# Moving the 32 modulation row products from VectorE to GpSimd and ScalarE in a single-core RWKV / PEER layer

## The chip, the cores and the metric

The kernel runs on one core of one Trainium2 chip. The core has five engines with an instruction queue each: TensorE (PE, with its weight loads PEld), VectorE (DVE), ScalarE (ACT), GpSimd (POOL) and SyncE (SP), which issues most of the transfers. They are held together by semaphores alone. The metric is the device time of one execution in microseconds (us), as a median over runs; lower is better. Start times in rows count from the start of the profiled span.

## The reference, cut to what matters

The layer modulates 512 latent tokens and 256 context tokens, projects them, mixes them in time, and ends in a layer of experts. The change concerns the modulation alone:

```python
def ada_split(cond, w_mod, b_mod):
    m = jax.nn.silu(cond) @ w_mod + b_mod
    return jnp.split(m, 6, axis=-1)

sh1, sc1, gt1, sh2, sc2, gt2 = [t[:, None, :] for t in ada_split(c, w_mod[l], b_mod[l])]
hx = rms_norm(x, g_pre_mix[l]) * (1.0 + sc1) + sh1
...
x = x + gt1 * rms_norm(mix_x, g_post_mix[l])
hx2 = rms_norm(x, g_pre_ffn[l]) * (1.0 + sc2) + sh2
x = x + gt2 * rms_norm(peer_ffn(hx2, ...), g_post_ffn[l])
```

`cond` has 1024 elements and `w_mod` 1024 x 6144. The first two of the six vectors are needed at once and are made by matrix products before the stage in question. The other four (gt1, sh2, sc2, gt2) are 4 x 1024 dot products of length 1024, needed only after the projection: 32 groups of 128, one row of `w_mod` transposed per partition.

## The kernel before, in words

The program is a row of stages (front, projection, pools, invert, scan, mix, experts) with a barrier of all engines between them. The change lies in the projection, `project`. There the work is cut into eight pairs of heads, j = 0 to 7, after three small tiles. A pair has three tiles of 128 columns, in the order k, r, v; tile n = 3j+3, 3j+4, 3j+5. Every engine walks the pairs in an order that is written out by hand, one instruction stream per engine, and all waits are semaphores.

For each tile, SP loads the weights (`weights`), ScalarE rounds them to the high part (`high`), VectorE subtracts to get the low part (`low`), TensorE makes the product as three passes over hi and lo parts (`product`), ScalarE copies it out of PSUM scaled (`scaled`), and VectorE adds the neighbouring tokens (`shift`).

TensorE's order in pair j is: product k, `lora` 0 (decay), product r, then, after waits on ScalarE's square of k and on its four tanh pieces (`decays`), the norm product, the gate product and the bonus product of the pair before; then product v, and `lora` 1 (rate).

ScalarE's order in pair j is: wait until VectorE has ended `addition` of pair j-2; `scaled` k, `high`, four exponentials of pair j-1 (`exps`), `squared`, `decays` (four tanh pieces, two affine passes), `scaled` r, `high`, `gate`, `rnorm` (which waits for VectorE's `bounded`), `scaled` v, `high`, `rates`, `turned`.

VectorE's order in pair j is: `shift` k, `low`, `unit`, `keys`, `queries` of pair j-1, `summed` (two scans), `shift` r, `low`, `bounded`, `bonus` and `keys_out` of pair j-1, `shift` v, `low`, `removal` and `addition` of pair j-1. In four places between these stands `dot(m)`, m = 4j to 4j+3: one instruction that multiplies a 128 x 1024 row block `wt` by `silu`, halves it and sums it into one column of `mc`. `columns`, in the last round, waits for all 32.

The row blocks lie in three buffers, `wt[:, m % 3, :]`. SP loads block m (`row_weights(m)`) once `dot(m - 3)` is done, and its queue is in order: behind the four row loads of a pair stand weight loads and the stores of `rec`. The conditioning vector itself has a tile of its own, `cond`, which also takes the unused elementwise output of the dot products. GpSimd only clears four small tiles at the start of the stage.

Of the kernel before, what the change touches and what calls it, by code (L numbers as in the profile page):

```python
# [16 lines left out]
ALU = mybir.AluOpType  # L17
ACT = mybir.ActivationFunctionType
AX = mybir.AxisListType

P = 128
D = 1024
# [334 lines left out]
def project(nc, sb, sem, g):  # L357
    gv, ident, blk, bank, record, rows_dram = (g[k] for k in ("gv", "ident", "blk", "bank", "record", "rows_dram"))
    tokens = ((g["hc_hi"], g["hc_lo"]), (g["hx_hi"], g["hx_lo"]))
    NM, MR = 4 * KT, 3  # L360
# [4 lines left out]
    with ExitStack() as st:  # L365
# [19 lines left out]
        cm = sb(st, "cm", [P, NC, CHUNK])  # L385
        rec = sb(st, "rec", [P, RC_N])
        wt = sb(st, "wt", [P, MR, D])
        cond = sb(st, "cond", [P, D])
        silu = sb(st, "silu", [P, D])
        mc = sb(st, "mod_dots", [P, NM])  # L390
        colv = sb(st, "colv", [P, 4, KT])
        rw = sb(st, "rw", [NM, P])
        s_wt = [sem(st, f"row_weights{k}_loaded") for k in range(MR)]
        s_cb, s_cth, s_si, s_dot, s_cv, s_ct, s_rw, s_rst = (sem(st, n) for n in (
            "cond_loaded", "cond_tanh", "cond_ready", "mod_dot", "columns_scaled", "mod_columns_turned", "rows_copied", "rows_stored"))
        chunks = lambda a: a.rearrange("p (c s) -> p c s", s=CHUNK)
        rr = rec[:, RC_R:RC_A].rearrange("p (d c s) -> p d c s", d=NDIR, c=NC - CC)
        ra, rk, rb = (rec[:, o:o + NDIR * T].rearrange("p (d c s) -> p d c s", d=NDIR, c=NC)
# [43 lines left out]
        with nc.Block() as block:  # L442
            @block.sync
            def _(sp):
# [19 lines left out]
                def row_weights(m):  # L464
                    if m >= NM:
                        return
                    if m >= MR:
                        sp.wait_ge(s_dot, m - MR + 1)
                    sp.dma_start(wt[:, m % MR, :], g["wrow_in"][m]).then_inc(s_wt[m % MR], 16)

                sp.dma_start(cond[:, :], g["c_in"].broadcast_to((P, D))).then_inc(s_cb, 16)
                sp.dma_start(pva[:, :, :], g["pvec_in"].rearrange("j p v -> p j v")).then_inc(s_pv, 16)
                lora_weights(0)
                lora_weights(1)
                for n in range(3, 8):
                    weights(n)
                for m in range(MR):
                    row_weights(m)
                for j in range(NPAIR + 1):
                    if j + 1 < NPAIR:  # L480
# [39 lines left out]
            @block.gpsimd  # L520
            def _(pool):
                pool.memset(ex[:, :, :, 0:1], 1.0).then_inc(s_c, 1)
                pool.memset(hc[:, :], -0.5 * DECAY_C).then_inc(s_c, 1)
                pool.memset(cm[:, :, :], 1.0).then_inc(s_c, 1)
                pool.wait_ge(s_c, 3)
                pool.memset(cm[:, :, 0:1], 0.0).then_inc(s_c, 1)

            @block.scalar
            def _(act):
# [21 lines left out]
                def squared(j):  # L551
                    act.wait_ge(s_zs, 3 * j + 4)
                    if j:
                        act.wait_ge(s_n2, j)
                    act.activation(ksq[:, :], zs[:, j % 2, 1, :], ACT.Square, scale=col(j, KK)).then_inc(s_sq, 1)

                def decays(j):
                    act.wait_ge(s_l0, j + 1)
                    if j:
                        act.wait_ge(s_ex, 4 * j)  # L560
                    for d in range(NDIR):
                        for (a, m), b in zip(SEG, (bank[4 + 2 * d], bank[5 + 2 * d])):
                            act.activation(dl[:, d, a:a + m], b[:, 0:m], ACT.Tanh, bias=col(j, HW + d), scale=0.5).then_inc(s_lt, 1)
                    for d in range(NDIR):
                        act.wait_ge(s_lt, 4 * j + 2 * d + 2)
                        act.activation(dl[:, d, :], dl[:, d, :], ACT.Identity, bias=hc[:, 0:1], scale=-0.5 * DECAY_C).then_inc(s_af, 1)
# [13 lines left out]
                def rates(j):  # L580
# [5 lines left out]
                    for d in range(NDIR):  # L586
                        act.wait_ge(s_at, 4 * j + 2 * d + 2)
                        if j:
                            act.wait_ge(s_k, 2 * j)
                        act.activation(kf[:, d, :], al[:, j % 2, d, :], ACT.Identity, bias=col(j, OKA),  # L590
                                       scale=col(j, HKA)).then_inc(s_kf, 1)

                def turned(j):
                    act.wait_ge(s_zs, 3 * j + 6)
                    for a, m in SEG:
                        act.activation(vd[:, 1, a:a + m], vd[:, 0, a:a + m][:, ::-1], ACT.Copy).then_inc(s_vr, 1)
# [1 line left out]
                high(0)  # L598
                high(1)
                act.wait_ge(s_cb, 16)  # L600
                act.activation(silu[:, :], cond[:, :], ACT.Tanh, scale=0.5).then_inc(s_cth, 1)
                act.wait_ge(s_vec, 1)
                for n in range(3):
                    scaled(n)
# [12 lines left out]
                for j in range(NPAIR):  # L617
                    if j >= 2:
                        act.wait_ge(s_b, 2 * (j - 1))
                    scaled(3 * j + 3)  # L620
                    high(3 * j + 5)
                    if j:
                        exps(j - 1)
                    squared(j)
                    decays(j)
                    scaled(3 * j + 4)
                    high(3 * j + 6)
                    gate(j)
                    rnorm(j)
                    if j:  # L630
                        act.wait_ge(s_bo, j)
                        act.wait_ge(s_st["v"], 16 * j)
                    scaled(3 * j + 5)
                    high(3 * j + 7)
                    rates(j)
                    turned(j)
                exps(NPAIR - 1)
                act.wait_ge(s_ct, 1)
                act.activation(rw[:, :], bank[6][0:NM, 0:P], ACT.Copy).then_inc(s_rw, 1)
# [2 lines left out]
            def _(dve):  # L642
# [100 lines left out]
                        dve.scalar_tensor_tensor(rb[:, d, :, :], chunks(al[:, j % 2, d, :]), 0.5, chunks(ei[:, d, :]), ALU.mult,  # L743
                                                 ALU.mult).then_inc(s_b, 1)

                def dot(m):
                    if m >= NM:
                        return
                    dve.wait_ge(s_wt[m % MR], 16 * (m // MR) + 16)
                    if m:  # L750
                        dve.wait_ge(s_dot, m)
                    dve.scalar_tensor_tensor(cond[:, :], wt[:, m % MR, :], 0.5, silu[:, :], ALU.mult, ALU.mult,
                                             accum_out=mc[:, m:m + 1]).then_inc(s_dot, 1)

                def columns():
                    dve.wait_ge(s_dot, NM)
                    for v, q in enumerate((0, 2, 1, 3)):
# [13 lines left out]
                for dst, src, m, o in ((HMU, slice(PV_MU, PV_MU + 3), 0.5, 0.0), (OMU, slice(PV_MU, PV_MU + 3), -1.0, 1.0),  # L771
                                       (HW, slice(PV_W0, PV_W0 + 4), 0.5, 0.0), (HKA, slice(PV_KA, PV_KA + 1), 0.5, 0.0),
                                       (OKA, slice(PV_KA, PV_KA + 1), -0.5, 1.0), (HRK, slice(PV_RK, PV_RK + 1), 0.5, 0.0)):
                    n = src.stop - src.start
# [1 line left out]
                ch(dve.tensor_copy(vva[:, :, KK:KK + 1], pva[:, :, PV_KK:PV_KK + 1]))  # L776
                dve.sem_inc(s_vec, 1)
                dve.wait_ge(s_cth, 1)
                dve.scalar_tensor_tensor(silu[:, :], silu[:, :], 1.0, cond[:, :], ALU.add, ALU.mult).then_inc(s_si, 1)
                dve.wait_ge(s_si, 1)  # L780
                dve.wait_ge(s_c, 4)
                for n in range(3):
# [4 lines left out]
                for j in range(NPAIR + 1):  # L787
                    if j < NPAIR:
                        shift(3 * j + 3)
                        low(3 * j + 5)  # L790
                    dot(4 * j)
                    if j:
                        unit(j - 1)
                        keys(j - 1)
                        queries(j - 1)
                    dot(4 * j + 1)
                    if j < NPAIR:
                        summed(j)
                        shift(3 * j + 4)
                        low(3 * j + 6)  # L800
                        bounded(j)
                    dot(4 * j + 2)
                    if j:
                        bonus(j - 1)
                        keys_out(j - 1)
                    if j < NPAIR:
                        shift(3 * j + 5)
                        low(3 * j + 7)
                    dot(4 * j + 3)
                    if j == NPAIR:  # L810
                        columns()
                    if j:
                        removal(j - 1)
                        addition(j - 1)
# [1912 lines left out]
```

## Time and profile before

| | |
|---|---|
| median of 3 runs | 2539.57 us (2539.25 to 2540.54) |
| the profiled execution | 2535.24 us, of which the span is 2533.4 us |
| the projection | from about 49 us to about 355 us of the span |
| busy share of the span | PE 79%, DVE 66%, ACT 34%, POOL 27% |
| mean granted TensorE clock | 0.92 of full speed |

The shares are averages over stages with different limits: the experts, over 1,300 us long, are kept by transfers, so the projection has to be read by itself, by windows and timelines of that stage. A busy TensorE is not one at its peak, since its matmuls overlap.

### The profile page before, as it was taken

The numbers are of one execution on the slowest core, as the hardware profiler recorded it, in microseconds if no ns is written. First come the engines' busy times: TensorE is split into PE (matmuls) and PEld (weight loads), VectorE is DVE, ScalarE is ACT, GpSimd is POOL, SyncE is SP. The second block draws the span as 40 slices with busy tenths as digits, with TensorE's granted clock in tenths as the row PEclk, the third lists the DMA queues.
The fourth block names the chain that finished last, engine by engine and source line by source line (L and its number), as shares of the span: only waits on it lengthen the run. The fifth ranks groups of instructions, "written<-read, shape, count | busy, mean of one in ns | idle before, by whom it ended". The sixth has DMA issues, their size and how long they took to land.

```text
span 2533.4 us, 40846 instructions
## 1 busy us (share of the span) xinstructions
PE 2013.9 (79%) x16281; PEld 1230.6 (49%) x16281; DVE 1661.4 (66%) x3506; ACT 853.6 (34%) x1682; POOL 680.0 (27%) x577
## 2 busy tenths in 40 slices
PE   5999947888678788887899887777777777778877
PEld 3766635666667776575455432333333333333332
DVE  4699964687034344554776777777777777777764
ACT  4666633465434343223223222222222121212121
POOL 0000020000112121002344445444444444444441
PEclk8999978988689999898999999999989999988999
DMA  6477653523443231436999999999999999999995
GB/s 240 155 254 250 224 204 143 186 72 117 176 166 140 104 137 45 169 117 242 421 420 415 383 420 416 420 421 419 421 419 421 420 421 419 421 420 421 421 421 214
DMA packets 136029, 742.01 MB, mean 293 GB/s; under 512 B 17920, under 2 KB 25120, under 8 KB 69280
## 3 DMA queue, kind: packets, MB, share of 16 engines
q0 software_dynamic: 73728, 536.90, 51.1%
q1 hardware_dynamic: 60960, 200.41, 21.8%
q8 instruction: 128, 2.10, 0.3%
q10 hardware_dynamic: 1152, 2.10, 0.2%
q14 instruction: 61, 0.50, 0.1%
HBM read 683.67 MB, written 55.69 MB: 292 GB/s over the span
## 4 chain that ended last, share of the span: by engine, by line
DMA 30%; PE 15%; DVE 4%; issue 3%; ACT 2%; POOL 0%; DVEq 0%; ACTq 0%
DMA uv<-in_uv_in,ic 30%; PE bank L2654 13%; DVE junk L2539 2%; DMA scores_dram<-later 1%; PE bank L92 1%; PE bank L94 1%; PE bank L93 1%; ACT dg L2451 1%; PE bank L2635 1%; POOL uv L2374 0%; DVE wql L2503 0%; ACT ge L2446 0%; ACT L2446 0%; DVE gc_ L2544 0%; ACT L2291 0%
## 5 line engine op out<-in xcount | busy, mean ns | idle before, releaser
L2654 PE MATMUL bank<-uv,dg 128*128 128x512 f32 x1664 | 816.1, 648 | 212.2 <-ACT dg L2451 212.1
L2654 PEld LDWEIGHTS bank<-uv,dg 128*128 128x128 f32 x1664 | 335.4, 206 | 682.8 <-issue 404.3
L2374 POOL DMA_INDIRECT uv<-in_uv_in,ic x416 | 478.2, 1150 | 627.8 <-PE bank L2654 556.5
L2539 DVE SCALAR_TENSOR_TENSOR junk<-uv,gr 128x1024 f32<-128x1024 f32 x416 | 510.1, 1226 | 185.7 <-DMA uv<-in_uv_in,ic 158.1
L2446 ACT ACTIVATE ge<-dt_ 128x4 f32<-128x4 f32 (+1 forms) x130 | 26.7, 205 | 945.1 <-DVE junk L2539 945.0
L2654 PE MATMUL bank<-uvx,dg 128*128 128x512 f32 x384 | 185.7, 641 | 52.5 <-ACT dg L2451 52.5
L2451 ACT ACTIVATE dg<-ident,gc_ 128x128 f32<-128x128 f32 x512 | 163.9, 390 | 31.2 <-DVE gc_ L2544 29.1
L2539 DVE SCALAR_TENSOR_TENSOR junk<-uvx,gr 128x1024 f32<-128x1024 f32 x96 | 117.7, 1226 | 58.6 <-DMA uvx<-in_uv_in,ic 56.0
L2654 PEld LDWEIGHTS bank<-uvx,dg 128*128 128x128 f32 x384 | 76.4, 204 | 161.7 <-issue 90.1
L2374 POOL DMA_INDIRECT uvx<-in_uv_in,ic x96 | 114.5, 1193 | 120.8 <-PE bank L2654 110.4
L92 PE MATMUL bank<-hx_hi,wzh 128*128 128x512 f32 x160 | 70.5, 440 | 34.9 <-DVE wzl L984 19.4
L925 POOL MEMSET uu<- 128x1920 f32 x4 | 6.8, 1697 | 305.9 <-POOLq L111 305.9
L92 PE MATMUL bank<-hx_hi,wh 128*128 128x512 f32 x216 | 85.2, 395 | 0.0
L93 PE MATMUL bank<-hx_lo,wh 128*128 128x512 f32 x216 | 84.4, 391 | 0.0
L94 PE MATMUL bank<-hx_hi,wl 128*128 128x512 f32 x216 | 84.1, 389 | 0.0
L1598 POOL TENSOR_TENSOR lv<-lk,ec 128x1536 f32<-128x1536 f32 x8 | 22.1, 2763 | 221.2 <-PE bank L1833 211.8
L2544 DVE TENSOR_TENSOR gc_<-ge,pe_ 128x4 f32<-128x4 f32 (+1 forms) x130 | 21.2, 163 | 80.8 <-ACT ge L2446 80.8
L1346 DVE TENSOR_TENSOR gm<-gz,gt 96x124 f32<-96x124 f32 (+15 forms) x62 | 55.0, 887 | 23.2 <-ACT gt L1243 22.1
L93 PE MATMUL bank<-hx_lo,wzh 128*128 128x512 f32 x160 | 66.7, 417 | 0.0
L94 PE MATMUL bank<-hx_hi,wzl 128*128 128x512 f32 x160 | 66.1, 413 | 0.0
L1583 POOL MEMSET mge<- 128x64 f32 x1 | 0.2, 156 | 237.2 <-POOLq L111 237.2
L92 PE MATMUL bank<-o_hi,wqh 128*128 128x512 f32 x128 | 58.4, 456 | 4.7 <-DVE wql L2503 4.7
(362 smaller groups left out, 3704.7 us busy)
## 6 DMA issues: line engine op xcount, KB each, us to landing
pair_record<-rec SPq DMA_DIRECT2D x32, 768.0 KB, 4.9
wt<-in_wrow_in SPq DMA_DIRECT2D x32, 512.0 KB, 4.4
wraw<-in_wpair_in SPq DMA_DIRECT2D x24, 512.0 KB, 3.6
xb<-pair_record SPq DMA_DIRECT2D x16, 768.0 KB, 6.2
wm<-in_wmod SPq DMA_DIRECT2D x4, 2048.0 KB, 20.9
wz<-in_wz_in SPq DMA_DIRECT2D x32, 256.0 KB, 3.3
wraw<-in_wq_in SPq DMA_DIRECT2D x16, 512.0 KB, 6.4
uv<-in_uv_in,ic POOLq DMA_INDIRECT x416, 28.1
```

The lines of the kernel that those rows point to most:

```text
L92: tensor.matmul(out, w_hi, x_hi, start=first, stop=False)
L93: tensor.matmul(out, w_hi, x_lo, start=False, stop=False)
L94: return tensor.matmul(out, w_lo, x_hi, start=False, stop=last)
L1346: ch(dve.tensor_tensor(o, gz[:, :, 0:n, u:u + 1].broadcast_to((NU, 4, n, w)), gt[b][:, :, u:u + 1, n:HB].broadcast_to((NU, 4, n, w)), ALU. ...
L1598: pool.tensor_tensor(lv[:, :, :, :], lk[:, :, :, :], wide, ALU.mult).then_inc(s_kp, 1)
L2374: pool.indirect_dma_start(ring(i), None, g["uv_in"], bass.IndirectOffsetOnAxis(ap=ic[:, s % ICR, k:k + 1], axis=0)).then_inc(su[row_slot[i ...
L2446: act.activation(ge[:, k0:k0 + m], dt[:, k0:k0 + m], ACT.Gelu).then_inc(s_ge, 1)
L2451: act.activation(dg[:, n % 2, k, :], ident[:, :], ACT.Copy, scale=gc[:, n % 2, k:k + 1]).then_inc(s_dg, 1)
L2539: dve.scalar_tensor_tensor(junk[:, :], ring(i)[:, 0:D], 1.0, hc[:, t % 2, :], ALU.mult, ALU.mult, accum_out=dt[:, k:k + 1]).then_inc(s_ud, 1)
L2544: dve.tensor_tensor(gc[:, n % 2, 0:m], ge[:, k0:k0 + m], rt.pe[:, s % ICR, k0:k0 + m], ALU.mult).then_inc(s_gc, 1)
L2635: mm = pe.matmul(bank[4 + t // 2][:, o:o + NKEYS], qt_[:, b, t * P:t * P + P], kt[:, 2 * h + b, :], start=True, stop=True)
L2654: mm = pe.matmul(acc(t, c)[:, :], dg[:, n % 2, k, :], ring(i)[:, D + 512 * c:D + 512 * c + 512], start=h == 0 and q == 0 and k == 0, stop= ...
```

## The change

VectorE's dot products go. GpSimd multiplies each row block by `silu` in place, and ScalarE passes over the product with a scale of 0.5 and its accumulator, which gives the sum. ScalarE's four passes of a pair stand after `squared`, after `decays`, after the `high` that follows `scaled` r, and after `turned`. The tile `cond` goes too: the conditioning vector is loaded into the third row buffer, and the third row load waits until `silu` is made. `row_weights` still waits for the same count, which ScalarE now raises.

```diff
-        cond = sb(st, "cond", [P, D])
+        cond = wt[:, MR - 1, :]
...
                 for m in range(MR):
+                    if m == MR - 1:
+                        sp.wait_ge(s_si, 1)
                     row_weights(m)
...
+                pool.wait_ge(s_si, 1)
+                for m in range(NM):
+                    pool.wait_ge(s_wt[m % MR], 16 * (m // MR) + 16)
+                    pool.tensor_tensor(wt[:, m % MR, :], wt[:, m % MR, :], silu[:, :], ALU.mult).then_inc(s_rp, 1)
...
+                def dot(m):
+                    act.wait_ge(s_rp, m + 1)
+                    act.activation(wt[:, m % MR, :], wt[:, m % MR, :], ACT.Copy, scale=0.5, accum_out=mc[:, m:m + 1]).then_inc(s_dot, 1)
+
...
                     squared(j)
+                    dot(4 * j)
                     decays(j)
+                    dot(4 * j + 1)
                     scaled(3 * j + 4)
                     high(3 * j + 6)
+                    dot(4 * j + 2)
                     gate(j)
                     rnorm(j)
...
                     turned(j)
+                    dot(4 * j + 3)
...
-                def dot(m):
-                    if m >= NM:
-                        return
-                    dve.wait_ge(s_wt[m % MR], 16 * (m // MR) + 16)
-                    if m:
-                        dve.wait_ge(s_dot, m)
-                    dve.scalar_tensor_tensor(cond[:, :], wt[:, m % MR, :], 0.5, silu[:, :], ALU.mult, ALU.mult,
-                                             accum_out=mc[:, m:m + 1]).then_inc(s_dot, 1)
```

The calls of `dot` in VectorE's loop are taken out in all four places.

On ScalarE, in pair 1 between the exponentials and `scaled` r, there stood before (`ksq` is `squared`, `dl<-bank` are the tanh pieces, `zs<-bank` is `scaled` r):

```order
L549 ACTIVATE ei<-dl 128x768
L555 ACTIVATE ksq<-zs,vva 128x768
L563 ACTIVATE dl<-bank,vva 128x256
L563 ACTIVATE dl<-bank,vva 128x512
L563 ACTIVATE dl<-bank,vva 128x256
L563 ACTIVATE dl<-bank,vva 128x512
L566 ACTIVATE dl<-dl,hcol 128x768 x2
L541 ACTIVATE zs<-bank,vva 128x512
```

and in the change there stands, at the same place:

```order
L555 ACTIVATE ei<-dl 128x768
L561 ACTIVATE ksq<-zs,vva 128x768
L601 ACTIVATE wt,mod_dots<-wt 128x1024
L569 ACTIVATE dl<-bank,vva 128x256
L569 ACTIVATE dl<-bank,vva 128x512
L569 ACTIVATE dl<-bank,vva 128x256
L569 ACTIVATE dl<-bank,vva 128x512
L572 ACTIVATE dl<-dl,hcol 128x768 x2
L601 ACTIVATE wt,mod_dots<-wt 128x1024
L547 ACTIVATE zs<-bank,vva 128x512
```

So one pass over a row product now stands ahead of the tanh pieces, for which TensorE waits, and a second one ahead of `scaled` r.

On VectorE, in pair 1 from the clamp (`bounded`) to the removal, there stood before:

```order
L681 TENSOR_SCALAR rn<-bank 128x512
L752 SCALAR_TENSOR_TENSOR cond,mod_dots<-wt,silu 128x1024
L722 TENSOR_TENSOR rec<-bank,rec 128x512
L723 COPY rec<-ex 128x24
L716 TENSOR_TENSOR rec<-kf,ei 128x768 x2
L656 SCALAR_TENSOR_TENSOR rec<-bank,vva,rec 128x255
L656 SCALAR_TENSOR_TENSOR rec<-bank,vva,rec 128x511
L659 SCALAR_TENSOR_TENSOR rec<-bank,vva,rec 128x255
L659 SCALAR_TENSOR_TENSOR rec<-bank,vva,rec 128x511
L649 TENSOR_TENSOR wl<-wraw,wh 128x1024
L752 SCALAR_TENSOR_TENSOR cond,mod_dots<-wt,silu 128x1024
L731 SCALAR_TENSOR_TENSOR rec<-uk,ex 128x768
```

and in the change:

```order
L695 TENSOR_SCALAR rn<-bank 128x512
L736 TENSOR_TENSOR rec<-bank,rec 128x512
L737 COPY rec<-ex 128x24
L730 TENSOR_TENSOR rec<-kf,ei 128x768 x2
L670 SCALAR_TENSOR_TENSOR rec<-bank,vva,rec 128x255
L670 SCALAR_TENSOR_TENSOR rec<-bank,vva,rec 128x511
L673 SCALAR_TENSOR_TENSOR rec<-bank,vva,rec 128x255
L673 SCALAR_TENSOR_TENSOR rec<-bank,vva,rec 128x511
L663 TENSOR_TENSOR wl<-wraw,wh 128x1024
L745 SCALAR_TENSOR_TENSOR rec<-uk,ex 128x768
```

The two dot products (of four in a pair) are gone and nothing takes their place on this engine; on GpSimd a block of 32 instructions `TENSOR_TENSOR wt<-wt,silu 128x1024` follows the clears, with one library instruction ahead of it.

## Rows read from the trace of the kernel before

**Rows 1.** Window of 30 us: length, PE, PEld, DVE, ACT, POOL busy (x count), clock, DMA.
```profile
233.00:263.00 30.00, 27.20 (x135) 20.66 (x133) 29.22 (x42) 19.82 (x30) 0.00 (x0) 1.00 0.71 246
```

**Rows 2.** Timeline of VectorE: start, length; the shift of k in pairs 2 and 7.
```profile
145.32 1.33 DVE L656 SCALAR_TENSOR_TENSOR zs<-bank,vva,zs 128x255 f32<-128x255 f32 x2 [0.54 <-ACT zs L541]
...
306.16 1.33 DVE L656 SCALAR_TENSOR_TENSOR zs<-bank,vva,zs 128x255 f32<-128x255 f32 x2 [0.54 <-ACT zs L541]
```

**Rows 3.** Timeline of TensorE, pairs 4 and 5; idle time before in brackets.
```profile
216.93 2.36 PE L853 MATMUL bank<-ksq,blk 128*128 128x256 f32 x4 [2.23 <-ACT dl L563]
...
241.65 0.50 PE L92 MATMUL bank<-hx_hi,wh 128*128 128x512 f32 x1
...
249.10 1.53 PE L853 MATMUL bank<-ksq,blk 128*128 128x256 f32 x4 [1.71 <-ACT dl L563]
...
251.78 0.68 PE L92 MATMUL bank<-hc_hi,wh 128*128 128x256 f32 x1
...
261.77 0.49 PE L832 MATMUL bank<-lin,lw 64*128 64x256 f32 x2 [1.09 <-DVE rec L722]
263.26 0.39 PE L92 MATMUL bank<-hc_hi,wh 128*128 128x256 f32 x1
...
271.80 1.57 PE L832 MATMUL bank<-lin,lw 64*128 64x256 f32 x8
```

**Rows 4.** Timeline of ScalarE in pair 5, from scaled k to the affine passes.
```profile
241.31 1.05 ACT L541 ACTIVATE zs<-bank,vva 128x256 f32<-128x256 f32 x2 [4.14 <-DVE rec L743]
...
246.14 0.93 ACT L555 ACTIVATE ksq<-zs,vva 128x768 f32<-128x768 f32 x1
246.97 1.99 ACT L563 ACTIVATE dl<-bank,vva 128x256 f32<-128x256 f32 x4
248.82 1.78 ACT L566 ACTIVATE dl<-dl,hcol 128x768 f32<-128x768 f32 x2
```

**Rows 5.** Windows of TensorE, norm to bonus, pairs 4 and 5: busy, clock, DMA.
```profile
216.90:221.30 4.40, 4.38 (x8) 0.61 0.38 156
249.10:251.80 2.70, 2.70 (x9) 1.00 0.23 88
```

**Rows 6.** Timeline of VectorE in pair 5: a dot product and what follows it.
```profile
245.25 1.22 DVE L752 SCALAR_TENSOR_TENSOR cond<-wt,silu 128x1024 f32<-128x1024 f32 x1
...
246.39 1.01 DVE L687 SCALAR_TENSOR_TENSOR uk<-zs,vva,rn 128x768 f32<-128x768 f32 x1
```

**Rows 7.** Timeline of ScalarE in the front: two passes that use the accumulator.
```profile
6.54 1.06 ACT L227 ACTIVATE sq<-xt 128x1024 f32<-128x1024 f32 x1 [3.59 <-DMA xt<-in_ctx_in]
...
7.72 1.06 ACT L227 ACTIVATE sq<-xt 128x1024 f32<-128x1024 f32 x1
```

**Rows 8.** Transfers: size, median us from issue to landing (the page's part 6).
```profile
wt<-in_wrow_in SPq DMA_DIRECT2D x32, 512.0 KB, 4.4
```

**Rows 9.** Groups by line on GpSimd: busy, mean ns | idle before.
```profile
L1598 POOL TENSOR_TENSOR lv<-lk,ec 128x1536 f32<-128x1536 f32 x8 | 22.1, 2763 | 221.2 <-PE bank L1833 211.8 <-DMA ec<-pair_record 9.4
```

**Rows 10.** Timelines of TensorE and ScalarE in pair 7: after product v; scaled v.
```profile
324.97 1.57 PE L832 MATMUL bank<-lin,lw 64*128 64x256 f32 x8
...
326.03 1.03 ACT L541 ACTIVATE rec<-bank,vva 128x256 f32<-128x256 f32 x2
```

**Rows 11.** Timelines of GpSimd and VectorE in the scan stage, side by side.
```profile
725.23 2.76 POOL L1598 TENSOR_TENSOR lv<-lk,ec 128x1536 f32<-128x1536 f32 x1 [34.49 <-PE bank L1833]
...
727.21 0.42 DVE L1701 TENSOR_TENSOR rkb<-bank,mge 128x256 f32<-128x256 f32 x1
```

**Rows 12.** Groups by line on VectorE in pair 4 alone: the halves of the three shifts, from PSUM.
```profile
L656 DVE SCALAR_TENSOR_TENSOR zs<-bank,vva,zs 128x511 f32<-128x511 f32 (+1 forms) x3 | 2.0, 654 | 0.6 <-ACT zs L541 0.5
...
L659 DVE SCALAR_TENSOR_TENSOR zs<-bank,vva,zs 128x511 f32<-128x511 f32 (+1 forms) x3 | 1.9, 653 | 0.0
...
L656 DVE SCALAR_TENSOR_TENSOR rec<-bank,vva,rec 128x255 f32<-128x255 f32 (+1 forms) x2 | 1.2, 615 | 0.1
L659 DVE SCALAR_TENSOR_TENSOR rec<-bank,vva,rec 128x255 f32<-128x255 f32 (+1 forms) x2 | 1.1, 609 | 0.0
```

More of the change, by code:

```diff
@@ L393, in project @@
         s_wt = [sem(st, f"row_weights{k}_loaded") for k in range(MR)]
-        s_cb, s_cth, s_si, s_dot, s_cv, s_ct, s_rw, s_rst = (sem(st, n) for n in (
-            "cond_loaded", "cond_tanh", "cond_ready", "mod_dot", "columns_scaled", "mod_columns_turned", "rows_copied", "rows_stored"))
+        s_cb, s_cth, s_si, s_rp, s_dot, s_cv, s_ct, s_rw, s_rst = (sem(st, n) for n in (
+            "cond_loaded", "cond_tanh", "cond_ready", "row_product_made", "mod_dot", "columns_scaled", "mod_columns_turned", "rows_copied", "rows_stored"))
         chunks = lambda a: a.rearrange("p (c s) -> p c s", s=CHUNK)
@@ L469, in row_weights @@
                     sp.dma_start(wt[:, m % MR, :], g["wrow_in"][m]).then_inc(s_wt[m % MR], 16)
-                sp.dma_start(cond[:, :], g["c_in"].broadcast_to((P, D))).then_inc(s_cb, 16)
+                sp.dma_start(cond, g["c_in"].broadcast_to((P, D))).then_inc(s_cb, 16)
                 sp.dma_start(pva[:, :, :], g["pvec_in"].rearrange("j p v -> p j v")).then_inc(s_pv, 16)
@@ L600, in _ @@
                 act.wait_ge(s_cb, 16)
-                act.activation(silu[:, :], cond[:, :], ACT.Tanh, scale=0.5).then_inc(s_cth, 1)
+                act.activation(silu[:, :], cond, ACT.Tanh, scale=0.5).then_inc(s_cth, 1)
                 act.wait_ge(s_vec, 1)
@@ L778, in _ @@
                 dve.wait_ge(s_cth, 1)
-                dve.scalar_tensor_tensor(silu[:, :], silu[:, :], 1.0, cond[:, :], ALU.add, ALU.mult).then_inc(s_si, 1)
+                dve.scalar_tensor_tensor(silu[:, :], silu[:, :], 1.0, cond, ALU.add, ALU.mult).then_inc(s_si, 1)
                 dve.wait_ge(s_si, 1)
@@ L790, in _ @@
                         low(3 * j + 5)
-                    dot(4 * j)
                     if j:
@@ L795, in _ @@
                         queries(j - 1)
-                    dot(4 * j + 1)
                     if j < NPAIR:
@@ L801, in _ @@
                         bounded(j)
-                    dot(4 * j + 2)
                     if j:
@@ L808, in _ @@
                         low(3 * j + 7)
-                    dot(4 * j + 3)
                     if j == NPAIR:
```

## The prediction

> **What bounds the kernel now.** I read the page first, then windows of 30 us over the projection, then the timelines of its three busy engines over one pair of heads. The window is the short way to the bound: of 30 us VectorE is busy 29.22, ScalarE 19.82, GpSimd not at all [rows 1]. TensorE's 27.20 can't be read like that, since its matmuls overlap, so its waits have to be looked at one by one.
>
> VectorE's timeline gives the pace. The shift of k comes at 145.32 in pair 2 and at 306.16 in pair 7 [rows 2], so five pairs take 160.84 us, 32.17 each. Its one idle piece per pair is the 0.54 in the brackets, where it waits for ScalarE's copy of k. ScalarE in turn had stood idle for 4.14 us until VectorE's last instruction of the addition [rows 4]. So the circle is: addition ends, ScalarE copies k, VectorE starts the next pair.
>
> TensorE's timeline shows how much it would do without VectorE. Product k ends, and `lora` starts, at 240.16 (the product r starts at 241.65, and a `lora` takes 263.26 - 261.77 = 1.49); the same point of the next pair is 271.80 [rows 3]. The 31.64 us between are: `lora` and r 7.23 (to 249.10 - 1.71 = 247.39), a wait for ScalarE's tanh pieces 1.71, norm, gate and bonus products 2.68, v 8.90 (to 261.77 - 1.09 = 260.68), a wait for VectorE's bonus 1.09, `lora` 1.49, k 8.54. Without any wait that is 28.84. The pair before is one of the slower ones: the first wait is 2.23 there and the group behind it takes 4.37 (216.93 to 221.30) for 2.68.
>
> The granted clock explains that: 0.61 in the stretch from 216.90 to 221.30, so partly at the lower level of 1.2 GHz, against 1.00 (2.4 GHz) from 249.10 [rows 5]. Ahead of the fall TensorE had stood idle for 2.23, ahead of the other for 1.71. Such a fall costs 4.37 - 2.68 = 1.69 us. Before the change it is hidden, as VectorE sets the pace.
>
> **What is removed.** Four dot products per pair. Each holds VectorE from 245.25 to 246.39, 1.14 us [rows 6], together 4.56. VectorE's own work is then 32.17 - 0.54 - 4.56 = 27.07 per pair.
>
> **What is added on ScalarE.** Four passes over 1024 elements with the accumulator. Two such passes start at 6.54 and 7.72 [rows 7]: 1.18 each, 4.72 per pair. ScalarE has the room (19.82 of 30), so only the place counts. The pass ahead of the tanh pieces delays what TensorE waits for. Behind it on ScalarE are tanh, affine passes and the copy of r, for which VectorE's scans and its shift of r wait.
>
> The new circle goes from the end of k through ScalarE. There, the copy and `high` of k and four exponentials take 4.83 (241.31 to 246.14), the square 0.83, tanh 1.85, and the norm product starts 0.28 after them [rows 3, 4]. Two things change. ScalarE no longer waits for the addition, so it starts 0.10 instead of 1.15 after `lora` starts (0.10 is my choice for a hand-over, which can't be under 0): 1.05 earlier. And the pass puts 1.18 in. TensorE's wait becomes 1.71 - 1.05 + 1.18 = 1.84. Its wait of 1.09 for the bonus goes, since VectorE is earlier by two dot products there. The pair takes 31.64 - 1.09 + 0.13 = 30.68, and VectorE's 27.07 fit into it with 3.61 to spare.
>
> Pairs 2 to 6 gain 5 x (32.17 - 30.68) = 7.45. Pairs 1 and 7 are not held by the addition in the same way: I charge 0.2 for the pass. At the end VectorE's chain closes the stage. ScalarE's copy of the last v starts at 326.03, though product v was over by 324.97 [rows 10]: 0.96 goes with the wait that held it, and the dot product between the last `low` and the removal, 1.14, too: 2.1. So 7.45 - 0.2 + 2.1 = 9.35 before what GpSimd does.
>
> **What is added on GpSimd.** 32 products of 128 x 1024 with two operands in SBUF. The nearest row is a product of 1536 elements, 2.763 us [rows 9]; by proportion 1.84, with some fixed part 1.9, four of them 7.6 per pair. As work of its own this is hidden: GpSimd is idle. ScalarE doesn't wait for it: a row lands 4.4 us after its issue [rows 8], the product ends some 6.3 after it, and between the pass that frees a buffer and the pass that needs it stand two other passes and, at the tightest, ScalarE's list from the end of one pair to behind the copy of r in the next, over 10 us (4.83 + 0.83 + 1.18 + 1.85 + 1.78, to the end of the affine passes alone) [rows 4, 7]. The library instruction ahead of the first product and the third row load's wait for `silu` I cost at nothing: `silu` is made ahead of the three small tiles, and the row loads stand behind five weight loads that wait for those tiles. If that cover were gone, the first pair's passes would start late, once.
>
> SP issues as many loads as before. The pair's four row loads now wait for ScalarE's passes, the last of them at the end of ScalarE's pair; behind it stand the stores of a, v and b, whose buffers are written again a pair later. I charge nothing; if that cover were gone, a late store would hold the next removal.
>
> **What two readers of SBUF do to each other** is the open price. In the scan stage a GpSimd product runs from 725.23 to 727.99, and VectorE's masking takes 0.42 within it [rows 11], which looks like no hold at all, the lower bound of 0. But those instructions have one operand in PSUM. Of VectorE's 27.07 here the shifts, 6.2, read PSUM [rows 12]; I take the other 20.9 to read two SBUF operands, and the trace before has no such instruction inside a GpSimd product. The upper bound is that each product holds VectorE for its full 1.9. I take a value near the lower row: one product of four is loaded so that it falls into VectorE's wait for product v; the other three, 5.7, meet two-operand work for 20.9 / 30.68 of the time, 3.88, which is 0.27 over the spare: 1.3 in five pairs. A longer wait of TensorE, and 1.84 is between 1.71 and 2.23, may also cost falls of the clock: I charge one, 1.7.
>
> The Trainium skill, SBUF — State Buffer, section Who interferes with whom, speaks against this change: a VectorE instruction with two SBUF inputs and a GpSimd instruction that reads SBUF exclude each other for a whole instruction. No run here shows it yet. By the masking row the sum would be without the 1.3; by the page it is with them or with more. The skill's GPSIMD Engine Reference, section Performance versus the Vector engine, gives 4497 ns for an fp32 addition of 2048 elements; 2.25 for our 1024 is my estimate from it, and with that the 1.3 would be 5 x (6.75 x 0.68 - 3.61) = 4.9, the gain 2.8.
>
> **Sum.** 9.35 - 1.3 - 1.7 = 6.35, rounded 6.4 us, all in the projection; the later stages start earlier behind a barrier and are unchanged. The profiled span of 2533.4 becomes 2527.0, its execution of 2535.24 becomes 2528.8. The median of the runs shown is 4.3 above that execution; I carry the same 6.4 over: 2539.57 - 6.4, rounded, **2533**.
>
> **The rivals.** Something under 0.2% (5.1 us) a measurement of this kernel can't tell from no change.
>
> *No change, by holds.* If products fall on VectorE's list at random, all four meet two-operand work: 7.6 x 20.9 / 30.68 = 5.2, or 1.6 over the spare. Pairs take 32.25 and the gain is 2.1 - 0.2 - 5 x 0.08 = 1.5: 2538. For it: VectorE stays over 90% busy in either case. Against it: one product falls into its wait.
>
> *No change, by the clock.* If 1.84 us of idling is enough for a fall, each pair pays 1.69: 30.68 + 1.69 = 32.37, so 5 x 0.2 + 2 x 1.7 + 0.2 - 2.1 = 2.5 us are lost: 2542. For it: falls follow a wait of 2.23. Against it: none follows 1.71, the nearer row.
>
> *Slower, by holds.* If three products of each pair hold VectorE in full, its pair takes 27.07 + 0.54 + 5.7 = 33.3, 1.14 more than now; six pairs lose 6.8, the end gives 2.1 back: 2544. With four it is 35.2, 18.2 - 2.1 = 16 lost: 2556. It decides from 4.56 of holds per pair, 1.14 of each 1.9. For it: nothing in the trace before excludes it. Against it: VectorE reads PSUM, or waits, for over a third of a pair.
>
> **How the numbers follow.** The forecast, from no holds and no fall (2530.2) to a gain of 4.5 (2535), has 0.5; its own range is 2529 to 2535. No change by holds 0.2, by the clock 0.15, slower 0.15. The range, 2528 to 2544, takes in a hand-over of 0 and a pass of 1.06 below and all but the heavier holds above. Faster 0.5, within 0.2% 0.33, slower 0.17.
>
> **What the profile after would show.** VectorE's pairs at 30.7 to 31.2 apart, with a wait ahead of the shift of v and not only ahead of that of k; TensorE's wait before the norm product 1.7 to 2.1 and none for the bonus; ScalarE's 4.1 us wait for the addition gone. Scans and low parts longer than their 1.7 and 1.2 us, or gaps that nothing releases, would show holds. The prediction is wrong if GpSimd's products take well over 1.9, if VectorE's work with two operands grows by over 3.6 us per pair, or if ScalarE waits for products.

## The result and the profile after

The changed kernel takes 2547.2 us (median; 2543.78 to 2552.26), the kernel before 2539.25 (2535.21 to 2540.54). The ratio is 1.0035, with a 95% interval from 1.0021 to 1.0049: slower by 0.35%. The forecast of 2533 and its range up to 2544 are missed, and so is its sign.

The loss lies in the projection. It is measured here from the load of `cond`, its first transfer, to the clearing of `uu`, the first work of the next stage: 49.54 to 356.4 before and 51.30 to 367.9 after, so 306.9 and 316.6 us. (The front ahead of it is not changed. It ended between 49.4 and 55.4 in the runs below, so lengths of the stage compare better than end times.)

VectorE's timeline of the changed kernel gives the pace, as [rows 2] did: the shift of k in pairs 2, 4, 5 and 7, and in pair 4 what was lengthened.

```profile
149.92 1.33 DVE L670 SCALAR_TENSOR_TENSOR zs<-bank,vva,zs 128x255 f32<-128x255 f32 x2 [0.54 <-ACT zs L547]
...
216.70 1.33 DVE L670 SCALAR_TENSOR_TENSOR zs<-bank,vva,zs 128x255 f32<-128x255 f32 x2 [0.54 <-ACT zs L547]
217.94 1.13 DVE L673 SCALAR_TENSOR_TENSOR zs<-bank,vva,zs 128x255 f32<-128x255 f32 x2
218.99 2.08 DVE L663 TENSOR_TENSOR wl<-wraw,wh 128x1024 fp32r<-128x1024 f32 x1
...
226.44 5.57 DVE L687 TENSOR_TENSOR_SCAN dl<-cm,dl 128x768 f32<-128x768 f32 x2
231.93 0.72 DVE L670 SCALAR_TENSOR_TENSOR zs<-bank,vva,zs 128x511 f32<-128x511 f32 x1
...
233.35 1.94 DVE L663 TENSOR_TENSOR wl<-wraw,wh 128x1024 fp32r<-128x1024 f32 x1
...
239.66 1.33 DVE L670 SCALAR_TENSOR_TENSOR rec<-bank,vva,rec 128x255 f32<-128x255 f32 x2 [1.01 <-ACT rec L547]
240.90 1.13 DVE L673 SCALAR_TENSOR_TENSOR rec<-bank,vva,rec 128x255 f32<-128x255 f32 x2
241.95 2.18 DVE L663 TENSOR_TENSOR wl<-wraw,wh 128x1024 fp32r<-128x1024 f32 x1
...
250.15 1.33 DVE L670 SCALAR_TENSOR_TENSOR zs<-bank,vva,zs 128x255 f32<-128x255 f32 x2 [0.54 <-ACT zs L547]
...
316.23 1.33 DVE L670 SCALAR_TENSOR_TENSOR zs<-bank,vva,zs 128x255 f32<-128x255 f32 x2 [0.54 <-ACT zs L547]
```

Five pairs take 166.31, 33.26 each against 32.17. The idle 0.54 ahead of the shift of k is still there, so VectorE still sets the pace, though it no longer has the dot products. GpSimd's timeline of the same pair (start, length) says why:

```profile
217.58 2.41 POOL L532 TENSOR_TENSOR wt<-wt,silu 128x1024 f32<-128x1024 f32 x1 [7.97 <-DMA wt<-in_wrow_in]
227.55 2.85 POOL L532 TENSOR_TENSOR wt<-wt,silu 128x1024 f32<-128x1024 f32 x1 [7.56 <-DMA wt<-in_wrow_in]
231.40 2.81 POOL L532 TENSOR_TENSOR wt<-wt,silu 128x1024 f32<-128x1024 f32 x1 [1.00 <-DMA wt<-in_wrow_in]
240.64 2.40 POOL L532 TENSOR_TENSOR wt<-wt,silu 128x1024 f32<-128x1024 f32 x1 [6.43 <-DMA wt<-in_wrow_in]
```

Lay the two side by side. A hold is here the time by which an instruction takes longer than it does undisturbed. The first product starts in the shift of k, which reads PSUM and keeps its length. The `low` behind that shift starts at 218.99 and is 0.86 longer than its 1.22, so it is released 2.27 after the product's start (217.58 + 2.27 = 218.99 + 0.86). The last product does the same to the `low` behind the shift of v: 0.96 longer, and 240.64 + 2.27 = 241.95 + 0.96. The second product starts while the first scan runs and is 0.45 longer than its undisturbed 2.40, so it waits; the two scans then take 5.57 for 3.41, 2.16 more. The third is 0.41 too long behind the second scan, and the `low` behind the shift of r is 0.72 too long. Together these are 4.70 us of holds on VectorE in the pair.

VectorE's two waits in the pair are answers to its own work, as ScalarE's rows show:

```profile
216.19 1.05 ACT L547 ACTIVATE zs<-bank,vva 128x256 f32<-128x256 f32 x2 [2.80 <-DVE rec L757]
...
236.26 0.84 ACT L576 ACTIVATE rn<-rn 128x768 f32<-128x768 f32 x1 [4.35 <-DVE rn L695]
...
239.16 1.04 ACT L547 ACTIVATE rec<-bank,vva 128x256 f32<-128x256 f32 x2
```

ScalarE copies k only when VectorE's addition has ended (L757), and VectorE's wait of 0.54 is for that copy. ScalarE's norm starts when VectorE's clamp has ended (L695), and the copy of v follows the norm without a gap; VectorE's wait of 1.01 is for that.

The groups by line over the stage: busy, mean ns | idle before. First come the rows of the kernel before for the two kinds that grow most, then those of the changed kernel.

```profile
L649 DVE TENSOR_TENSOR wl<-wraw,wh 128x1024 fp32r<-128x1024 f32 x27 | 32.8, 1216 | 0.1
L673 DVE TENSOR_TENSOR_SCAN dl<-cm,dl 128x768 f32<-128x768 f32 x16 | 27.2, 1745 | 0.1
```

```profile
L663 DVE TENSOR_TENSOR wl<-wraw,wh 128x1024 fp32r<-128x1024 f32 x27 | 46.0, 1707 | 0.1
L687 DVE TENSOR_TENSOR_SCAN dl<-cm,dl 128x768 f32<-128x768 f32 x16 | 43.2, 2739 | 3.5 <-ACT dl L572 3.5
...
L532 POOL TENSOR_TENSOR wt<-wt,silu 128x1024 f32<-128x1024 f32 x32 | 88.5, 2769 | 188.7 <-DMA wt<-in_wrow_in 188.7
```

The `low` parts and the scans alone are 29.2 us longer (13.2 and 16.0), against 4.56 removed in each of eight pairs. GpSimd's 188.7 us idle before the products are all waits for rows, so the landing of a row decides where a product falls.

TensorE's norm product, which [rows 3] showed behind waits of 1.71 and 2.23, now waits 2.96 in this pair:

```profile
225.02 1.53 PE L854 MATMUL bank<-ksq,blk 128*128 128x256 f32 x4 [2.96 <-ACT dl L569]
```

### The profile page after: what moved, and what is told of

It is laid out like the page before. It is cut to its first block, busy times and chain, and to the rows that moved or that the text cites. A ratio compares the mean times of both kernels' runs of the same rounds, so it can differ in the third digit from the quotient of the medians.

```text
span 2542.6 us, 40848 instructions
## 1 busy us (share of the span) xinstructions
PE 1997.8 (79%) x16281; PEld 1221.1 (48%) x16281; DVE 1661.1 (65%) x3442; ACT 885.3 (35%) x1746; POOL 772.6 (30%) x609
## 4 chain that ended last, share of the span: by engine, by line
DMA 30%; PE 14%; DVE 5%; issue 3%; ACT 2%; POOL 1%; DVEq 0%; ACTq 0%
DMA uv<-in_uv_in,ic 29%; PE bank L2655 12%; DVE junk L2540 2%; POOL uv L2375 1%; DMA scores_dram<-later 1%; PE bank L92 1%; PE bank L94 1%; PE bank L93 1%; ACT dg L2452 1%; PE bank L2636 1%; DVE wql L2504 0%; ACT ge L2447 0%; ACT L2447 0%; DVE gc_ L2545 0%; ACT L2292 0%
## 5 line engine op out<-in xcount | busy, mean ns | idle before, releaser
L2655 PE MATMUL bank<-uvx,dg 128*128 128x512 f32 x384 | 175.7, 611 | 48.3 <-ACT dg L2452 48.1
L532 POOL TENSOR_TENSOR wt<-wt,silu 128x1024 f32<-128x1024 f32 x32 | 88.5, 2769 | 188.7 <-DMA wt<-in_wrow_in 188.7
```

Source lines behind the costliest of these rows:

```text
L532: pool.tensor_tensor(wt[:, m % MR, :], wt[:, m % MR, :], silu[:, :], ALU.mult).then_inc(s_rp, 1)
L2655: mm = pe.matmul(acc(t, c)[:, :], dg[:, n % 2, k, :], ring(i)[:, D + 512 * c:D + 512 * c + 512], start=h == 0 and q == 0 and k == 0, stop= ...
```

## The experiments

The theory: a GpSimd product with two operands in SBUF and a VectorE instruction with two operands there exclude each other, and since VectorE sets the pace, what it loses makes the pair longer. Rival A: ScalarE's passes cost it, by delays to the tanh pieces and so to TensorE and its clock. Rival B: the start of the rows, which waits for `silu`. What was measured, with the length of the stage as above and the mean pair (from the shift of k in pair 2 to that in pair 7). The kernel before was run again beside the experiments, with medians of 2537.35 to 2540.31; each ratio is to those runs.

| run | median us | ratio to before (95%) | stage | pair |
|---|---|---|---|---|
| before | 2539.25 | | 306.9 | 32.17 |
| the change | 2547.2 | 1.0035 (1.0021 to 1.0049) | 316.6 | 33.26 |
| e1_sums_only | 2527.62 | 0.9944 (0.9926 to 0.9962) | 296.6 | 30.53 |
| e2_products_only | 2546.29 | 1.0026 (1.0011 to 1.0041) | 314.2 | 33.07 |
| e4_zeros | 2527.59 | 0.9945 (0.9925 to 0.9966) | 296.2 | 30.53 |
| e8_one_operand | 2526.99, one run | | 296.0 | 30.53 |
| e10_before_and_products | 2574.99 | 1.0149 (1.0130 to 1.0169) | 337.8 | 36.66 |
| e7_sum_behind_decays | 2521.21 | 0.9929 (0.9906 to 0.9952) | 289.2 | 29.49 |
| e3_in_shifts | 2535.10 | 0.9980 (0.9966 to 0.9995) | 303.2 | 31.60 |
| e5_passes_later | 2530.74 | 0.9970 (0.9956 to 0.9984) | 298.8 | 31.15 |
| e6_one_dot | 2522.76 | 0.9943 (0.9923 to 0.9963) | 290.7 | 29.93 |
| e9_behind_low | 2521.53 | 0.9937 (0.9921 to 0.9952) | 291.2 | 29.88 |

**e1_sums_only: the change without GpSimd.**

```diff
-                pool.wait_ge(s_si, 1)
-                for m in range(NM):
-                    ...
                 def dot(m):
-                    act.wait_ge(s_rp, m + 1)
+                    act.wait_ge(s_wt[m % MR], 16 * (m // MR) + 16)
```

> The products on GpSimd are left out: ScalarE sums the raw rows at the same four places of each pair, so GpSimd is idle in the projection and the row results are those of unscaled rows. Theory (the products hold VectorE): low takes 1.22 us and the scan 1.75 each again, VectorE's own work is 27.1 us per pair, the pair is about 30.7, and the time 2528 to 2534 us. Rival A (the passes on ScalarE cost it: they make the tanh of the decays and the waits of TensorE late, or TensorE's clock falls more): the pair stays above 32.2 us and the time at 2542 to 2549. Rival B (the start of the rows, which now waits for silu): the same 2542 or more, with the loss before the first pair.

It takes 12.7 us less than before (2540.31 in the same comparison): the passes alone are no loss, and rivals A and B fall (the third row load waits for `silu` here too). The pair is 30.53, and `low` and the scan take 1216 and 1745 ns in the mean, as before.

**e2_products_only: the change without the passes.**

```diff
-                        sp.wait_ge(s_dot, m - MR + 1)
+                        sp.wait_ge(s_rp, m - MR + 1)
...
-                    dot(4 * j)
```

> The four passes of each pair are left out on ScalarE; GpSimd multiplies as in the change and its product alone releases the row's buffer, and the sums are zeros. Theory (the products hold VectorE): 2542 to 2549 us, with low and scan about as long as in the change and a pair of about 33 us. Rival A (the passes on ScalarE): 2528 to 2535, with a pair below 31 us.

The slowdown is here: a pair of 33.07 with ScalarE's list as it was before. `low` takes 1617 ns in the mean and the scan 2665.

**e4_zeros: GpSimd as long at work, without reading.**

```diff
-                    pool.tensor_tensor(wt[:, m % MR, :], wt[:, m % MR, :], silu[:, :], ALU.mult).then_inc(s_rp, 1)
+                    for n in range(2):
+                        if m or n:
+                            pool.wait_ge(s_gz, 2 * m + n)
+                        pool.memset(gz[:, :], 0.0).then_inc(s_gz, 1)
+                    pool.memset(wt[:, m % MR, :], 0.0).then_inc(s_rp, 1)
```

> GpSimd writes zeros in place of each product: two times 128x1024 into a scratch tile and once into the row's buffer, an estimate of 2.9 us from 0.95 us for 96x1024 zeros, so it is as long at work as with the products but reads nothing in SBUF; the passes then sum zeros. Theory in its narrow form (it is the product's reading of SBUF that holds VectorE): low 1.2 us and scan 1.75 us, 2528 to 2535 us. Theory in its wide form (any GpSimd access to SBUF holds): low and scan as long as in the change and 2542 to 2549.

The narrow form holds. Groups by line of this run: GpSimd writes zeros for 91.7 us, and VectorE has its old lengths.

```profile
L669 DVE TENSOR_TENSOR wl<-wraw,wh 128x1024 fp32r<-128x1024 f32 x27 | 32.7, 1216 | 0.1
L693 DVE TENSOR_TENSOR_SCAN dl<-cm,dl 128x768 f32<-128x768 f32 x16 | 27.3, 1745 | 4.1 <-ACT dl L578 3.6
...
L537 POOL MEMSET row_zeros<- 128x1024 f32 x64 | 61.1, 954 | 169.1 <-DMA wt<-in_wrow_in 167.2
L538 POOL MEMSET wt<- 128x1024 f32 x32 | 30.6, 956 | 0.0
```

**e8_one_operand: GpSimd reads one operand.**

```diff
-                    pool.tensor_tensor(wt[:, m % MR, :], wt[:, m % MR, :], silu[:, :], ALU.mult).then_inc(s_rp, 1)
+                    pool.tensor_scalar(wt[:, m % MR, :], wt[:, m % MR, :], 0.5, None, ALU.mult).then_inc(s_rp, 1)
```

> The change with GpSimd's product replaced by a multiplication of the row by 0.5 in place, so that GpSimd reads one operand in SBUF in place of two; the row results lack the factor silu. Theory (any reading of SBUF by GpSimd holds VectorE's instructions with two operands there, for as long as it runs): low and the scan are lengthened where they overlap it, in proportion to how long it takes (if it takes 1.2 us, half of the lengthening in the change: low about 1.45 us, scan about 2.2; if 2.4, as in the change). Rival (only two-operand work on both engines collides): low 1.22 and scan 1.75, and 2527 to 2533 us.

The time is the rival's, the lengths are neither's: `low` 1341 ns in the mean, the scan 1992. GpSimd's multiplication takes 2.77, longer than the product, and yet holds less. VectorE's timeline, then GpSimd's:

```profile
217.31 4.20 DVE L687 TENSOR_TENSOR_SCAN dl<-cm,dl 128x768 f32<-128x768 f32 x2
...
222.85 2.05 DVE L663 TENSOR_TENSOR wl<-wraw,wh 128x1024 fp32r<-128x1024 f32 x1
...
231.56 1.22 DVE L663 TENSOR_TENSOR wl<-wraw,wh 128x1024 fp32r<-128x1024 f32 x1
...
241.10 1.44 DVE L663 TENSOR_TENSOR wl<-wraw,wh 128x1024 fp32r<-128x1024 f32 x1
```

```profile
218.30 3.34 POOL L532 TENSOR_SCALAR wt<-wt 128x1024 f32<-128x1024 f32 x1 [6.07 <-DMA wt<-in_wrow_in]
222.79 2.77 POOL L532 TENSOR_SCALAR wt<-wt 128x1024 f32<-128x1024 f32 x1 [1.15 <-DMA wt<-in_wrow_in]
230.40 2.78 POOL L532 TENSOR_SCALAR wt<-wt 128x1024 f32<-128x1024 f32 x1 [4.84 <-DMA wt<-in_wrow_in]
240.42 2.78 POOL L532 TENSOR_SCALAR wt<-wt 128x1024 f32<-128x1024 f32 x1 [7.24 <-DMA wt<-in_wrow_in]
```

A `low` that starts 0.06 after it loses 0.83, one that starts 0.68 after it 0.22, one that starts 1.16 after it nothing: it holds for the first 0.9 us of its 2.77. Why so short is open. Pair 4 has 1.62 us of holds (0.79 in the scans, 0.83 in a `low`) and is no longer than in e1: VectorE has at least that much to spare.

**e10_before_and_products: the products added to the kernel before.**

```diff
+                for m in range(NM):
+                    pool.wait_ge(s_wt[m % MR], 16 * (m // MR) + 16)
+                    ...
+                    pool.tensor_tensor(side[:, :], wt[:, m % MR, 0:832], silu[:, 0:832], ALU.mult).then_inc(s_rp, 1)
```

> The kernel before, with all its dot products on VectorE, and GpSimd besides multiplying 832 of the 1024 columns of each row into a tile that nobody reads (an estimate of 1.95 us each, from 2.40 us for 1024); a row's buffer is released by both. Theory (exclusion: each product holds VectorE's next instruction with two operands in SBUF for nearly its own length, and VectorE sets the pace): four products hold 4 to 6.5 us per pair, the pair goes from 32.17 to 36 to 38 us, and the time to 2568 to 2590 us. Rival (VectorE's waits take the holds up, as the prediction had it for a part): a pair below 34 us and less than 2552.

The pair is 4.5 us longer, the stage 30.9 and the whole 38, as the theory had it: a product whose result nobody uses costs VectorE what it holds. Here `queries` (1125 ns in the mean for 685), the dot product (1377 for 1219) and the last part of the addition (1061 for 953) pay beside `low` (1881 for 1216). Over the stage these four are 31.8 us longer (7.1, 5.1, 1.7 and 17.9), close to the 30.9.

**e7_sum_behind_decays: what bounds the pair without holds.** The edit to e1:

```diff
-                    dot(4 * j)
                     decays(j)
+                    dot(4 * j)
```

> No products, as e1_sums_only (pair 30.53 us, 2527.6), and the first pass of each pair moved from ahead of the decays' tanh to directly behind the decays. Theory (with the holds gone the pair is set by the circle of TensorE and ScalarE, in which that pass is ahead of the tanh): the pair falls by about its 1.04 us to 29.5, and the time by 6 to 8 us to 2520 to 2523. Rival (the pair is set by something else, such as VectorE's waits for v, which the pass doesn't touch): 30.5 as before, 2526 to 2530.

The pair falls by the length of the pass, 1.04, to 29.49. So without holds the circle of TensorE and ScalarE sets the pace, and the pass ahead of the tanh pieces stands in it.

**e3_in_shifts: the products placed.** Each waits for VectorE to come to a shift, and two of ScalarE's passes in each pair move behind the work next to them (not in the cut shown):

```diff
+                    j, i = divmod(m, 4)
+                    if i == 1:
+                        pool.wait_ge(s_ld, 2 * j + 2)
+                    elif i == 2 and j == 0:
+                        pool.wait_ge(s_mx, 2)
+                    elif i:
+                        pool.wait_ge(s_k, 2 * j)
+                    elif j > 1:
+                        pool.wait_ge(s_b, 2 * j - 2)
```

> The whole change, with each product made to wait until VectorE has come to one of the three shifts of the pair (one operand in PSUM): one in the shift of k, one in that of r, two in VectorE's wait for v and the shift of v after it; the passes follow their products on ScalarE, one of them ahead of the rates. Theory (only VectorE's instructions with two operands in SBUF are held): low 1.2 to 1.4 us and scan 1.75 to 1.9 each, products about 2.4 each, a pair of 30.7 to 31.2, and 2529 to 2535 us. Rival C (a product slows VectorE whatever it reads, or the shifts take the holds instead): the shifts of 6.2 us grow by 1 us or more each and the time stays at 2541 to 2549.

Scans are at 1745 ns again and products at 2395, and the sign turns, but `low` is at 1562 ns and the pair at 31.60 us, where 1400 and 31.2 were the most expected. One reason is that the shift of r is too short: VectorE's row, then GpSimd's.

```profile
224.88 2.21 DVE L672 TENSOR_TENSOR wl<-wraw,wh 128x1024 fp32r<-128x1024 f32 x1
```

```profile
223.61 2.39 POOL L541 TENSOR_TENSOR wt<-wt,silu 128x1024 f32<-128x1024 f32 x1 [10.57 <-DVE dl L696]
```

`low` behind it loses 1.0, and again ends its wait 2.27 after the product's start. ScalarE waits 3.60 for that product ahead of the norm, and VectorE behind ScalarE. The other reason is the clock. The five pairs take 31.95, 31.28, 32.22, 31.28 and 31.27, and the two long ones, 2 and 4, are those in which the granted clock fell in the 2.7 us from the start of the norm product, to 0.50 (all at the lower level of 1.2 GHz) and 0.70 (partly); in the others it was 1.00. In pair 4 the norm, gate and bonus products take 4.29 (219.41 to 223.70) for 2.68, and ScalarE's copies of v and of the next k then wait for TensorE (0.81 and 1.39). TensorE's rows of pairs 4 and 7, with a fall and without:

```profile
219.41 1.86 PE L863 MATMUL bank<-ksq,blk 128*128 128x256 f32 x4 [2.51 <-ACT dl L578]
...
314.19 1.53 PE L863 MATMUL bank<-ksq,blk 128*128 128x256 f32 x4 [2.51 <-ACT dl L578]
```

**e5_passes_later** moves ScalarE's passes behind the work that others wait for:

```diff
-                    dot(4 * j)
                     decays(j)
                     scaled(3 * j + 4)
                     high(3 * j + 6)
-                    dot(4 * j + 1)
+                    dot(4 * j)
...
                     high(3 * j + 7)
-                    dot(4 * j + 2)
+                    dot(4 * j + 1)
                     rates(j)
                     turned(j)
+                    dot(4 * j + 2)
```

> The products placed in the shifts as in the run before (e3_in_shifts), and ScalarE's passes moved out of its own chains: the first of a pair from ahead of the decays' tanh to behind the conversion of the third next tile, the second from ahead of the norm's table load to behind the conversion after v is scaled, the third to the end of the pair. Theory (what e3 lost against the run without products is two things, 1.0 us per pair by which the product in the short shift of r still holds low, and ScalarE's waiting for that product ahead of the norm): ScalarE no longer waits 3.6 us for a product, low stays at 1.5 to 1.6 us in the mean, the pair falls to 29.6 to 30.5, and the time is 2521 to 2529 us. Rival (VectorE is still the pace, by holds that only move): a pair of 31.3 or more, 2533 or more.

The pair is 31.15. ScalarE's wait for products is gone, but only 0.45 of the pair was won, between the two expectations, and 0.13 against e3's pairs without a fall of the clock. `low` grew to 1715 ns in the mean (1562 in e3): as VectorE's wait for v became shorter (10.4 us in seven pairs for 17.4), the second of the two products there held the `low` behind it for longer (2.60 us in four of the pairs, where e3 has 1.68 at most). The holds had moved, which the theory had not counted.

**e6_one_dot** gives one row of four back to VectorE, in that wait, and starts the last product behind it:

```diff
                         keys_out(j - 1)
                     if j < NPAIR:
+                        dot(4 * j + 1)
                         shift(3 * j + 5)
```

> As e5_passes_later, but the second row of each pair goes back to VectorE as a dot product of 1.14 us behind the keys for the record, in VectorE's wait for the scaled v; three products stay on GpSimd, one in the shift of k, one in that of r, one in that of v. Theory: the dot lies in a wait that is there anyway, low behind v is no longer held, ScalarE has a pass less, and the time is that of e5_passes_later or up to 4 us less, 2519 to 2529. Rival (the dot's 1.14 us add to VectorE's pace): 4 to 9 us more than e5_passes_later.

The pair is 29.93 and the time 2522.76: faster than both kernels, and 8.0 less than e5, where at most 4 were expected. In its rows the dot product stands where the wait was, and the shift of v follows without one (VectorE):

```profile
225.41 1.21 DVE L771 SCALAR_TENSOR_TENSOR wt<-wt,silu 128x1024 f32<-128x1024 f32 x1
226.55 0.07 DVE L771 DVE_READ_ACCUMULATOR wt<-wt,silu 128x1 f32 x1
226.55 1.27 DVE L678 SCALAR_TENSOR_TENSOR rec<-bank,vva,rec 128x255 f32<-128x255 f32 x2
```

**e9_behind_low** starts the product of the shift of r only behind the `low` there:

```diff
                     pool.wait_ge(s_ld, 2 * j + 2)
+                    pool.wait_ge(s_lo, min(3 * j + 7, NT))
```

> As e6_one_dot (2522.8 us, pair 29.93), but the product that ran in the short shift of r, where it held low behind it for 1.0 us, starts only behind that low, over the clamp and the bonus, which read PSUM (1.6 us). Theory (a product holds the next VectorE instruction with two operands in SBUF until 2.27 us after its own start): low behind r takes 1.2 us again, the first of the two keys for the record takes 0.6 to 0.7 us longer, and the pair falls by 0.3 to 0.4 us to 29.5 to 29.7; 2518 to 2522 us. Rival (the hold grows with what the next instruction reads, or the norm's chain on ScalarE is now late): a pair of 29.9 or more, 2522 to 2526.

`low` of r is back at 1.21, but the pair only at 29.88, not 29.7. What pays in its place is not the keys for the record but the small copy ahead of them, with its one operand in SBUF (VectorE, then GpSimd):

```profile
218.39 0.68 DVE L745 TENSOR_TENSOR rec<-bank,rec 128x512 f32<-128x512 f32 x1
218.99 1.13 DVE L746 COPY rec<-ex 128x24 f32<-128x24 f32 x1
220.04 1.81 DVE L739 TENSOR_TENSOR rec<-kf,ei 128x768 f32<-128x768 f32 x2
```

```profile
217.67 2.40 POOL L540 TENSOR_TENSOR wt<-wt,silu 128x1024 f32<-128x1024 f32 x1 [13.04 <-DVE wl L672]
```

The copy takes 0.17 otherwise; the bonus before it, with an operand in PSUM, runs through. The theory's "two operands" was too narrow for what is held. The times of e6 and e9 can't be told apart by their intervals.

## Why the prediction was wrong

- **The bound and what is removed** held: VectorE sets the pace before, and its own work without the dot products is 27.07.
- **The new circle** held: TensorE's wait ahead of the norm was put at 1.84, and e1 shows 12.3 us in seven pairs, 1.76; the pair was put at 30.68 and is 30.53. The 9.35 us ahead of GpSimd's effect are 306.9 - 296.6 = 10.3 in e1. Part of that is a balance of errors: at the end it won about 1.0 (50.28 before from the last shift of k to the next stage, 49.30 in e1) where 2.1 were reckoned; the pairs won more, 8.2 for 7.45. A pass holds ScalarE for 1.04 (221.85 to 222.89 in the changed kernel), not 1.18.
- **The clock** was charged with one fall of 1.7, and falls cost nothing in the changed kernel: pair 4, whose norm group ran at 1.00 behind the wait of 2.96, takes 33.45, and pair 5, where it ran at 0.50 behind one of 4.24 at 258.46, takes 33.36. In e1, with waits of 1.70 to 1.76, the norm group's matmuls keep 379 to 592 ns in every pair: no fall there. Its premise, that the length of the wait tells, doesn't hold: 2.23 had a fall before, 2.96 had none here, and in e3 a wait of 2.51 had one in pair 4 and none in pair 7. What decides it, these runs don't show.
- **"ScalarE doesn't wait for it"** held in the changed kernel: no pass waited for a product. ScalarE's wait for the addition, which was to be gone, stayed, at 2.80 in pair 4.
- **The step that failed is "What two readers of SBUF do to each other"**, priced at 1.3 us for the stage. It is the difference between the change and e1, 316.6 - 296.6 = 20.0 us, and three of its parts were wrong. (a) The product: 1.9 by proportion, 2.40 undisturbed, of which 2.27 hold. (b) The place: the product meant for VectorE's wait for v comes at 240.64, in the shift behind that wait, and holds `low`; all four met two-operand work, 4.70 in pair 4 where 3.88 were charged. (The 20.9 us of two-operand work counted the clamp and the bonus too, 1.7, which read PSUM; that error works the other way.) (c) The spare: 3.61 was the pair less VectorE's work, as if it were free to be filled. But VectorE's waits of 0.54 and 1.01 are answers to its own instructions (the addition releases ScalarE's copy of k; the clamp releases the norm and with it the scaled v), so a hold ahead of them pushes them on. Free were 30.53 - 27.07 - 1.55 = 1.91. Holds of 4.70 less 1.91 are 2.79; pair 4 took 33.45, 2.92 over 30.53. That agreement is close to bookkeeping, since the waits are read from the same pair; the check from outside is e8, whose 1.62 of holds lie under 1.91 and cost nothing.
- **The rival "slower, by holds"** described what happened, with a chance of 0.15. That its pair of 33.3 is the measured 33.26 is luck: it took 5.7 of holds by three products and 0.54 of waits, and pair 4 has 4.70 by four products and 1.55 of waits.
- **The row that misled** is [rows 11], the masking of 0.42 within a product: its operand lies in PSUM, as the prediction said, so it could not show a hold, and it still drew the price to its side. The Trainium skill, SBUF — State Buffer, section Who interferes with whom, had the rule that decides: a VectorE instruction with two inputs in SBUF contends with a GpSimd instruction that reads there, not with one that only writes. The trace agrees on each count: the scan and the product wait for each other (0.45 and 2.16), the shifts with PSUM don't wait, the zeros of e4 hold nothing. The estimate of 2.25 for the product, from the Trainium skill's GPSIMD Engine Reference, section Performance versus the Vector engine, was nearer to the measured 2.40 than the 1.9 of the sum.

## What to carry to other kernels

Work moved to an idle GpSimd is not free when VectorE sets the pace: a product of 2.4 us held VectorE's next instruction with two SBUF operands until 2.27 us after its own start, twice the 1.14 of the dot product that it replaced. Before counting an engine's idle time as spare, ask whether the wait answers to that engine's own earlier instruction; if so it moves with any delay. Where such a product is wanted, start it by a semaphore when VectorE comes to work on PSUM or to a wait: placing the products, with two passes moved behind them, took the ratio from 1.0035 to 0.9980 (e3). With the passes moved further and one row of four as a dot product in VectorE's wait it was 0.9943 (e6).

## What the runs showed of the hardware that was not expected

- VectorE is let go 2.27 us after the start of a product of 2.40, and 0.9 us after the start of a one-operand multiplication of 2.77 (e8). The Trainium skill, SBUF — State Buffer, section Who interferes with whom, says that whoever issues first has the shared ports for the whole instruction; it says so of a VectorE mode that uses both of its ports. The measurement here is shorter: a little with two operands, by two thirds with one.
- GpSimd's multiplication by a constant, with one operand in SBUF, is slower (2.77) than its product of two operands there (2.40), on the same 128 x 1024. The profile's spans on GpSimd are rough, but three products back to back take 7.09 in e3, 2.36 each.
- A copy of 128 x 24 from SBUF to SBUF on VectorE was held for 0.96 (1.13 for 0.17, e9). The Trainium skill, in the same section, counts copies among what can contend with GpSimd. This row agrees.
